# Two edits to a decoder step on one core: the pooling stage in split fp32r, and expert rows added in scratch memory with the last item brought back by one-hot matmuls

## The edit

Both edits come together.

**Pooling stage.** Tokens, state, pooled values and weights are split into fp32r parts, so that PE runs fp32r matmuls. The coefficient table is loaded as `CPF` and cast by POOL in three parts to `CP`, after the three inverse roots; the band of the first tile is rounded and a small correction `plow` added. PE clears the banks at the start and then goes tile by tile: 8 matmuls with the high part `HNH`, 8 short ones with `plow` for tile 0, 8 with the low part `HNL`; at the end 8 and 8 for the state and 8 for the low part of tile 2, 72 in all. ACT casts tokens, state, pooled values and weights; DVE makes each remainder. The product with `PW` takes 72 fp32r matmuls. SP loads the gain before tiles 1 and 2, no longer waits for `pool_out`, and loads only the identity of the constants early.

**Expert rows.** `X` (with 128 spare rows) is stored into scratch memory as `XD` when it is normed for the router, by POOL. Gates are picked for each slot by 12 small matmuls after the first eight units (`MG`, `GT`, `GC`). ACT multiplies by the gate while it copies to `YS`, and POOL scatters with an add into `XD`. In the last item the wait for the seventh scatter is on ACT before the fourth group of units; SP then loads `X` back from `XD` during the item. The hidden rows of the last chunk are turned one unit earlier, and the last down unit is finished half by half. Its gated result is split into `YH` (ACT) and `YL` (DVE), and 12 matmuls with a one-hot matrix `BACK` put the rows at their tokens in PSUM, from where DVE adds them to `X`.

```diff
@@ SP
-        sp.wait_ge(pool_out, 16 * 2)
         for c in range(RING_D):
             load_dense(sp, c, c)
...
-        sp.wait_ge(y_last, 16)
         for t in range(NT):
-            rows = YD[1 + 2 * t * TT:1 + 2 * (t + 1) * TT, :].rearrange("(p i) d -> p (i d)", i=2)
-            sp.dma_start(YG[t][:, :, :].rearrange("p i d -> p (i d)"), rows).then_inc(y_in[t], 16)
+            sp.wait_ge(unit_used, NU * (before_last + 1) + NF + GU2)
+            sp.dma_start(X[:, t, :], XD[CAP + t * TT:CAP + (t + 1) * TT, :]).then_inc(x_back, 16)
@@ POOL
         roots_of(0)
+        pool.wait_ge(inverse_root, NT)
+        pool.wait_ge(pool_c_in, 16)
+        for i, (lo, hi) in enumerate(POOL_PARTS):
+            if i:
+                pool.wait_ge(pool_table, i)
+            nc.gpsimd.tensor_copy(CP[:, lo:hi], CPF[:, lo:hi]).then_inc(pool_table, 1)
...
-            pool.indirect_dma_start(YD, bass.IndirectOffsetOnAxis(IDXY[:, 0:1], 0), YS[:, :], None).then_inc(y_stored, 16)
...
-        pool.indirect_dma_start(YD, bass.IndirectOffsetOnAxis(IDXY[:, 0:1], 0), YS[:, :], None).then_inc(y_last, 16)
+            pool.indirect_dma_start(XD, bass.IndirectOffsetOnAxis(IDXY[:, 0:1], 0), YS[:, :], None, compute_op=ALU.add)\
+                .then_inc(y_stored, 16)
+        nc.gpsimd.tensor_copy(GC[:, :], GT[:, bass.ds(before_last, 1)]).then_inc(gate_picked, 1)
@@ ACT, item
+                if last and i == DN0:
+                    act.wait_ge(y_stored, 16 * j + TOKENS_STORED)
...
-                elif i == GU0 - 1:
+                elif i == (GU0 - 2 if last else GU0 - 1):
                     hidden_high(2, j)
...
-                nc.scalar.copy(YS[:, h * 512:(h + 1) * 512], PS[:, 4 + h, :]).then_inc(i_y, 1)
+                if h == 0 or last:
+                    act.wait_ge(back_half, h + 1) if last else act.wait_ge(unit_used, NU * (j + 1) + NF + len(order))
+                nc.scalar.activation((YH if last else YS)[:, h * 512:(h + 1) * 512], PS[:, 4 + h, :], ACT.Copy,
+                                     scale=GC[:, 0:1]).then_inc(i_y, 1)
@@ DVE, pooling stage
-        norm(0, G[0][:, :])
-        for d in range(0, KD, 2):
-            dve.wait_ge(pool_mm, d + 1)
-            V_.tensor_copy(DT[:, d, :], PS[:, d, 0:T]).then_inc(pool_dve, 1)
...
+        for t in range(NT):
+            norm(0, G[0][:, :], (t,))
+            tokens_split(t)
+        dve.wait_ge(pool_high, NT + 1)
+        V_.tensor_tensor(STL[:, :], ST[:, :], STH[:, :].bitcast(F32), ALU.subtract).then_inc(pool_low, 1)
...
+        for d in range(0, KD, 4):
+            for i in range(4):
+                pooled(d + i)
+            pool_weights(d // 4)
@@ DVE, end
         def add_rows(t):
-            dve.wait_ge(y_in[t], 16)
-            link(V_.scalar_tensor_tensor(out=X[:, t, :], in0=YG[t][:, 0, :], scalar=RC[:, 6, t:t + 1], in1=X[:, t, :],
-                                         op0=ALU.mult, op1=ALU.add))
-            V_.scalar_tensor_tensor(out=X[:, t, :], in0=YG[t][:, 1, :], scalar=RC[:, 7, t:t + 1], in1=X[:, t, :],
-                                    op0=ALU.mult, op1=ALU.add).then_inc(x_added, 1)
+            dve.wait_ge(x_back, 16 * NT)
+            dve.wait_ge(back_mm, t + 1)
+            V_.tensor_tensor(X[:, t, :], X[:, t, :], PS[0:TT, back_bank(t):back_bank(t) + 2, :].rearrange("p b n -> p (b n)"),
+                             ALU.add).then_inc(x_added, 1)
@@ PE, pooling stage
-                        ins = mm(PS[0:TT, 2 * t + half, gg * 256:(gg + 1) * 256], DT[:, 2 * g + c, t * TT:(t + 1) * TT],
-                                 PW[:, 2 * g + c, :], start=(c == 0), stop=(c == 1))
+                        ins = three(PS[0:TT, 2 * t + half, g % 2 * 256:(g % 2 + 1) * 256], DTH[:, n, cols], DTL[:, n, cols],
+                                    PWH[:, n, :], PWL[:, n, :], c == 0, c == 1)
@@ PE, end
+        pe.wait_ge(back_ready, 1 + NT)
+        for t in range(NT):
+            for h in range(2):
+                if t == 0:
+                    pe.wait_ge(back_ready, 1 + NT + h + 1)
+                cols = slice(h * 512, h * 512 + 512)
+                mm(PS[0:TT, back_bank(t) + h, :], BACK[:, t, :], YH[:, cols], start=True, stop=False, skip_group_check=True)
+                ins = mm(PS[0:TT, back_bank(t) + h, :], BACK[:, t, :], YL[:, cols], start=False, stop=True, skip_group_check=True)
+            ins.then_inc(back_mm, 1)
```

More of the change, by code:

```diff
@@ L39 @@
 BUF = 15
+BUF2 = BUF + 1
 EPS = 1e-6
@@ L335, in program @@
     EA = place("EA", [P, 1024], F32, H_OFF + 8192)
-    YG = [place(f"YG{t}", [TT, 2, D], F32, FFN_OFF + 2 * t * 4 * D) for t in range(NT)]
     RT = place("RT", [TT, 10, NT, NE], F32, G_OFF)
@@ L1385, in _ @@
             low_first(n + HIGH) if n + HIGH < NF else split(0, n + HIGH - NF)
+        dve.wait_ge(r_cnt_mm, 3)
+        link(V_.tensor_copy(GT[:, :], PS[:, 5, 0:MAXI]))
+        link(V_.tensor_scalar(IS0[:, :], IDX[:, 0:MAXI], 0.0, cn("part"), ALU.is_equal, ALU.mult))
+        V_.scalar_tensor_tensor(out=IDS[:, :], in0=IDX[:, 0:MAXI], scalar=float(CAP - 1), in1=IS0[:, :], op0=ALU.add, op1=ALU.add)\
+          .then_inc(i_idx, 1)
         def item(j, last):
@@ new lines, in pool_tile @@
+        def pool_tile(t, d, part):
+            wide = P if t < NT - 1 else TT
+            return mm(PS[:, d, t * TT:t * TT + wide], part[:, t, d * P:(d + 1) * P], pm[min(t, 1)][:, d // 2, 0:wide],
+                      start=False, stop=False, skip_group_check=True)
+        for t in range(NT - 1):
+            pe.wait_ge(pool_table, t + 1)
+            pe.wait_ge(pool_high, t + 1)
+            for d in range(KD):
+                pool_tile(t, d, HNH)
+                if t == 0:
+                    mm(PS[:, d, SMP:SMP + BUF2], HNH[:, 0, d * P:(d + 1) * P], lows[:, d // 2, :], start=False, stop=False,
+                       skip_group_check=True)
+            pe.wait_ge(pool_low, t + 1)
+            for d in range(KD):
+                pool_tile(t, d, HNL)
@@ new lines, in _ @@
+        pe.wait_ge(pool_high, NT)
+        for d in range(KD):
+            pool_tile(NT - 1, d, HNH)
+        pe.wait_ge(pool_table, 3)
+        pe.wait_ge(pool_high, NT + 1)
+        for d in range(KD):
+            mm(PS[:, d, 0:SMP], STH[:, d * P:(d + 1) * P], state[:, d // 2, :], start=False, stop=False, skip_group_check=True)
+        pe.wait_ge(pool_low, NT + 1)
+        for d in range(KD):
+            pool_tile(NT - 1, d, HNL)
+            mm(PS[:, d, 0:SMP], STL[:, d * P:(d + 1) * P], state[:, d // 2, :], start=False, stop=True,
@@ L1883, in _ @@
             unit(FIRST[n], NU + n, n, n % HIGH)
+        pe.wait_ge(diag_made, 3)
+        for v in range(2):
+            for n in range(2 * NT):
+                ins = mm(PS[:, 5, 0:MAXI + 1], OB[:, n, :], MG[:, v, n, :], start=(v == 0 and n == 0), stop=(v == 1 and n == 2 * NT - 1),
+                         skip_group_check=True)
+        ins.then_inc(r_cnt_mm, 1)
         pe.wait_ge(items_known, 2)
@@ L1898, in item @@
                 turn_tokens(j + 1)
-            units(j, order, DN1, GU0)
+            units(j, order, DN1, GU0 - 1 if last else GU0)
             if not last:
@@ L1902, in item @@
             turn_hidden(2, j)
+            units(j, order, GU0 - 1 if last else GU0, DN2 if not last else GU0)
+            pe.wait_ge(i_atl, 6 * j + 6)
             if not last:
-                units(j, order, GU0, DN2)
-            pe.wait_ge(i_atl, 6 * j + 6)
-            units(j, order, len(order) - 3, len(order))
+                units(j, order, DN2, NU)
+                return
+            units(j, order, GU0, GU0 + 2)
+            n = NF + GU0 + 2
+            pe.wait_ge(unit_low, NU * (j + 1) + n + 1)
+            for h in range(2):
+                for i in range(2):
+                    cols = slice((2 * i + h) * 512, (2 * i + h + 1) * 512)
+                    ins = three(PS[:, 4 + h, :], ATH[:, 4 + i, :], ATL[:, 4 + i, :], UH[n % HIGH][:, cols],
+                                LOWS[n % RING][:, cols], False, i == 1)
+                ins.then_inc(back_half, 1)
         with pe.Fori(0, before_last) as j:
```

300 lines of the change are left out of this document (187 added, 113 removed).

## What the kernel has to compute

```python
def multiscale_pool(h_ext, n_out, w_pool, scale):       # groups g with windows 2, 4, 8, 16
    ...
        mean = (csg[:, hi] - csg[:, lo]) / cnt
        groups.append(mean - h_out[:, :, c0:c1])
    d = jnp.stack(groups, axis=2).astype(h_ext.dtype)
    y = jnp.einsum('btgc,gcd->btgd', d, w_pool).reshape(B, n_out, D)
    return y * scale

def moe_swiglu(h, w_router, b_router, w_gate, w_up, w_down):
    ...
    for e in range(N_EXPERTS):
        out = out + gates[:, e:e + 1] * swiglu(t, w_gate[e], w_up[e], w_down[e])
```

## The kernel as it stood

| | us |
|---|---|
| runs shown, median of 3 (lowest to highest) | 1456.08 (1453.92 to 1458.16) |
| profiled execution, own time | 1455.75 |
| span of its trace | 1453.9 |
| first dense matmul starts at | 59.48 |
| expert stage, first unit starts at | 650.87 |
| expert stage, one item of the loop | 95.1 |
| last item's last result copied from | 1425.81 |

### Profiler output for the unedited kernel

How to read it: one execution, slowest core, us unless ns; L and a number is a source line. 1 busy time by engine, 2 the same in 40 slices (tenths; PEclk the granted TensorE clock), 3 DMA queues, 4 the chain that set the end, 5 groups by cost and what they waited for, 6 DMA issues and landing times.

```text
span 1453.9 us, 19177 instructions
## 1 busy us (share of the span) xinstructions
PE 1359.0 (93%) x6856; PEld 1116.3 (77%) x6856; DVE 950.0 (65%) x906; ACT 786.9 (54%) x776; POOL 78.1 (5%) x111
## 2 busy tenths in 40 slices
PE   5899999989979999959999999999999999999982
PEld 4789899978667777547888888888888888888871
DVE  2533333455446454247888888888888888888883
ACT  1423332334445233126777777777777777777761
POOL 1000000002200000010001001010010000100001
PEclk9899999999969999969999999999999999999996
DMA  8543525221210422467999999999999999999924
GB/s 267 184 145 116 168 96 168 76 97 50 54 47 1 154 72 53 155 242 279 370 360 375 381 372 387 364 366 395 362 379 377 360 395 363 374 383 367 382 101 127
DMA packets 136563, 354.99 MB, mean 244 GB/s; under 512 B 18282, under 2 KB 54458, under 8 KB 136177
## 3 DMA queue, kind: packets, MB, share of 16 engines
q1 hardware_dynamic: 133337, 343.72, 65.5%
q0 software_dynamic: 3184, 10.71, 2.0%
HBM read 346.73 MB, written 7.82 MB: 244 GB/s over the span
## 4 chain that ended last, share of the span: by engine, by line
PE 85%; SPq 4%; DVE 3%; issue 2%; ACT 2%; DMA 2%; POOL 1%; ACTq 0%; DVEq 0%; POOLq 0%
PE PS L1452 24%; PE PS L1453 24%; PE PS L1454 24%; PE PS L1722 2%; SPq L523 1%; PE PS L1855 1%; SPq L519 1%; SPq L521 1%; PE PS L1477 1%; PE PS L1466 1%; PE PS L1791 1%; PE PS L1618 1%; PE PS L1702 1%; PE PS L1628 1%; PE PS L1848 1%
## 5 line engine op out<-in xcount | busy, mean ns | idle before, releaser
L987 DVE TENSOR_TENSOR LOW<-RAW,UH 128x2048 fp32r<-128x2048 f32 x275 | 628.4, 2291 | 155.6 <-ACT UH L684 155.6
L684 ACT CAST UH<-RAW 128x2048 fp32r<-128x2048 f32 x275 | 526.1, 1914 | 254.7 <-PE PS L1454 254.7
L1452 PE MATMUL PS<-UH,XH 128*128 128x512 f32 (+1 forms) x768 | 292.9, 381 | 1.4 <-DVE XL L1349 1.4
L1454 PE MATMUL PS<-UH,XL 128*128 128x512 f32 (+1 forms) x768 | 290.9, 379 | 0.0
L1453 PE MATMUL PS<-LOW,XH 128*128 128x512 f32 (+1 forms) x768 | 290.9, 379 | 0.0
L1452 PEld LDWEIGHTS PS<-UH,XH 128*128 128x128 f32 x768 | 145.7, 190 | 30.6 <-DVE XL L1349 1.8
L1454 PEld LDWEIGHTS PS<-UH,XL 128*128 128x128 f32 x768 | 145.5, 190 | 29.3
L1453 PEld LDWEIGHTS PS<-LOW,XH 128*128 128x128 f32 x768 | 145.7, 190 | 29.0
L1452 PE MATMUL PS<-UH,ATH 128*128 128x512 f32 x352 | 139.2, 395 | 4.7 <-DVE ATL L1365 4.7
L1453 PE MATMUL PS<-LOW,ATH 128*128 128x512 f32 x352 | 138.4, 393 | 0.0
L1454 PE MATMUL PS<-UH,ATL 128*128 128x512 f32 x352 | 138.0, 392 | 0.0
(11 more groups left out here) (276 smaller groups left out, 1609.5 us busy)
## 6 DMA issues: line engine op xcount, KB each, us to landing
RAW<-in_moe_w_down SPq DMA_DIRECT2D x88, 1024.0 KB, 5.1
RAW<-in_moe_w_gate SPq DMA_DIRECT2D x64, 1024.0 KB, 5.1
RAW<-in_moe_w_up SPq DMA_DIRECT2D x64, 1024.0 KB, 5.1
RAW<-in_moe_w_gate SPq DMA_DIRECT2D x24, 768.0 KB, 6.3
RAW<-in_moe_w_up SPq DMA_DIRECT2D x24, 768.0 KB, 6.7
PAIR<-in_ffn_w_gate SPq DMA_DIRECT2D x11, 1024.0 KB, 5.4
PAIR<-in_ffn_w_up SPq DMA_DIRECT2D x11, 1024.0 KB, 7.9
RAW<-in_ffn_w_down SPq DMA_DIRECT2D x11, 1024.0 KB, 5.0
```

Source lines behind the costliest of these rows:

```text
L684: nc.scalar.copy(dst, src).then_inc(unit_high, 1)
L987: V_.tensor_tensor(dst, src, high.bitcast(F32), ALU.subtract).then_inc(unit_low, 1)
L1452: mm(out, wh, xh, start=start, stop=False, skip_group_check=True)
L1454: return mm(out, wl, xh, start=False, stop=stop, skip_group_check=True)
```

## Measured

Change in run time: -1.7%.

| | before | after |
|---|---|---|
| median, first comparison | 1457.12 us (4 executions) | 1431.20 us (4 executions, 1429.18 to 1440.75) |
| ratio | | 0.9834 (95%: 0.9808 to 0.9861) |
| the change once more | 1456.67 us (11 executions) | 1433.92 us (6 executions), 0.9831 (0.9808 to 0.9854) |
| profiled execution, span | 1453.9 us | 1429.1 us |

The change is faster by 1.7%, 25.9 us by the medians and 24.8 us by the two traces. The sum is near for reasons that are not all those forecast, as a table of landmarks shows (start of the same instruction in both traces, us; the middle rows are ACT's casts and squares, which are easy to pair).

The account below looks back on a forecast made before the run. The prediction took PE as the bound, with 85% of the span on it. Front -1.0, middle -0.3 and end -18.5 took the profiled 1455.75 to 1436.0 us, range 1427 to 1443.

Parts of the forecast that it names:

- The front: Start through pooling and product to first dense matmul: about 58.5 instead of 59.48, -1.0 us (from -9.8 to +5).
- The late table: Pooling stage: POOL's table casts held up beside DVE's operations, 2.9 us lost, 1439; chance 0.07.
- The pooling stage at the high clock: Front: PE's clock already high during pooling, 8 us more gained, 1428; chance 0.18.
- the forecast's lower end: Front, all at the high level: DVE's remainders keep the banks until about 31, product 8.4 us; -9.8.
- The middle: `MV` matmuls, gate matmuls, stores and reload of `X`, scatter waits: -0.3 us (from -1.7 to +1).
- The end: Last units and the way to the span's end: -18.5 us (from -15 to -20).
- The way behind the last cast: From last PSUM cast to last norm: 11.7 instead of 24.6 us, 12.9 saved; output stores keep 3.48.
- The third addition: End, behind the last cast: DVE's addition after two additions and a norm, 1.3 us, giving 1427.3.
- The idle time saved: Last item, gap before `ATH`: 2.1 to 2.3 us instead of 4.67, 2.7 gained by idle time.
- The clock's part: Last three units: clock stays high behind the shorter gap, 8.16 instead of 11.05 us, 2.9 gained.
- The rival of 0.15: Last item: clock still falls behind the shortened gap, giving back 2.9 us, 1439; chance 0.15.
- two rivals at 0.05 each: Expert items: adding scatter makes weights the bound (1470 at 12 us), or seventh scatter lands late (1440); 0.05 each.

Follow-up runs that it names:

- warm_c: The change plus full-height filler matmuls that change no value, behind the first inverse root and in PE's later waits; 1426.87 us, ratio 0.9795.

## Looking back

### Why the prediction was right, and where it was wrong

**The front, forecast -1.0, measured -3.2.** Right: the pace of the pooling matmuls (0.21), and that they would be slow. Too high were the sizes. The last root ended at 15.52 instead of 16.24, since the tiles now go one by one, so the table came at 16.3 and not 17.0. ACT's casts out of PSUM came every 0.43 and then every 0.33 us instead of 0.46, so its last weight cast ended at 33.91 and not 35.75. The last link was then not that cast but DVE's own queue, four remainders and the weights' without a pause from 32.77 to 35.65, and the product started at 35.70 and not 37.2. The product ran at half pace for 3.5 us where I took 5.8 from the last item, and took 10.3 us instead of 11.2. Five other traces with this pooling stage have the first dense matmul from 55.67 to 57.54: forecast 58.5 was outside all of them. The three with the old stage have it from 58.31 to 59.48, so about 1 us of the 3.2 can be the single execution's.

**The late table, a rival at 0.07.** It did not come. POOL's last root did wait, 1.43 us from 14.09, beside DVE's norm from 13.82 to 15.10; it cost under 1 us, and the first cast behind it took 0.7, as forecast. The Trainium skill ("SBUF — State Buffer", section "SBUF: two separate sides") has such operations of DVE and GpSimd shut each other out for a whole instruction: the trace agrees for the root, and the cast that decides met none.

**The pooling stage at the high clock, a rival at 0.18.** Not in the change, in no execution that was profiled. What spoke for it, the granted column of 1.00, was no evidence: no record of the clock stands behind it. `warm_c` shows that the mechanism is real and what it is worth: pooling in 8.2 us instead of 15.6 and the product from 31.5, where the forecast's lower end had about 31. But in the wait for DVE the pace falls again, the product begins at half of it, and 4.7 us are won at the first dense matmul, not 8.

**The middle, forecast -0.3, measured -4.8.** This is the step that failed. Its sum took over the stages between pooling and the last item at their old length. 1.2 us come from a shorter stretch of low clock at the dense start; it is no certain gain, since that stretch was 6.0, 4.9 and 2.9 us long in three traces with the old pooling stage. 2.9 us come from the base address of the large tiles, shown by two kernels that move nothing else; I had not looked at where the shorter table of constants puts them, and the trace of before, with its one base, could not have shown it. The rest, some 0.6 us, lies in attention and `MV`. The twelve gate matmuls shortened the wait behind them from 2.84 to 1.61, and in the profiled execution the clock fell all the same. Over all traces without a filler in it, it fell behind 2.84 in three of three and behind 1.6 in three of seven, so that they may keep the clock up in some executions.

**The end, forecast -18.5, measured -16.8.** The way behind the last cast was worked out at 12.9 saved (15.2 us left) and is 12.9 (15.15 left). That agreement is luck in part: two errors of 1.1 us cancel. The third addition was to end 7.1 us behind the last cast and ended 8.2 behind it, since DVE waited 1.08 us for the first tile's root before its norm, a wait that the sum does not have. The last tile's square, root and norm then took 3.5 us where the sum has 4.6, although the terms it names make only 3.3 and a few handovers of 0.2. The idle time saved was 2.76 for 2.7. The clock's part was 1.1 instead of 2.9: the assumption that 2 us of idle time leave the clock high failed in the profiled execution, and held in three of six. The rival of 0.15 was thus right in half of the executions, at 1.6 us instead of 2.9.

The trace of before could have warned of it. The prediction had no row nearer than gaps of 4.45 and 4.67 us, but the same trace has one of 2.25, at the end of the dense stage (PE's timeline, and the window behind it):

```profile
310.43 0.45 PE L1452 MATMUL PS<-UH,AH 128*112 128x512 f32 x1 [2.25 <-DVE AL L1047]
```

```profile
311.50:314.50 3.00, 3.00 (x8) 2.15 (x8) 0.00 (x0) 0.00 (x0) 0.00 (x0) 0.50 0.00 0
```

The clock falls there in all thirteen traces. The gap of 4.45, on the other hand, was no support: the column reads 0.50 from 634 us on, ahead of that gap (636.5 to 640.9).

**The scatter, two rivals at 0.05 each.** Neither: the item's length does not depend on the add, and the seventh scatter landed 8.1 us after its issue at 1343.58; in the last item ACT waited for PE alone, 0.9 us at most.

So -1.0, -0.3, -18.5 became -3.2, -4.8, -16.8. The total came out near because two gains were taken too small, by 2.2 and 4.5 us, and one too large, by 1.7: the sum was off by 5.0 of 24.8 us, and that it is no more is luck.

### What to carry to other kernels

Behind the last matmul, price the chain instruction by instruction, and write down each wait for another engine: here the sum came out within 0.1 us only because a wait that was left out (1.1 us) met a piece taken too long (1.1 us). Before a gap is assumed to be harmless to the clock, look through the whole trace for a gap of that length and read the clock behind it. Where a change alters the size of any table, look at where it puts the big tiles, and compare the pace of untouched loops in the two traces before any gain is ascribed to the edit. When PE's clock is in play, profile the same kernel more than once before a difference of 1 to 2 us in one stage is explained.

### What was not expected of the hardware

- With the base of the large tiles 32 bytes lower (78464 instead of 78496) an item takes 94.85 us instead of 95.12, 0.28% less, in two pairs of kernels that differ in that alone. The gate and up units take the difference (56.04 and 56.32 us), the down units hardly any (30.09 and 30.12).
- In the first 39 us of the change PE ran at half pace, while the granted column, for want of a record, read 1.00. Behind 26 filler matmuls of one row it still ran at half pace, behind 28 of 128 rows it did not (0.214 and 0.112 us a pooling matmul).
- In two executions of one program the clock fell at different places: in one near 600 and 614 us (0.82 and 0.79 in the windows there), in the other in neither; that made 3.0 us. The cause stays open.
